# Where in a weight stream groups of four touching ring slots may form: from unit 4 on, not from unit 70

### What is the reference?

```python
def reference(x, mem, rel_bias, w_in, ...):
    mix = hybrid_mixer(...)            # x @ w_in, two attentions, two branch projections, output projection
    x = layer_norm(ALPHA * x + mix, ...)
    x = layer_norm(ALPHA * x + memory_attention(x, mem, mem_w_q, mem_w_k, mem_w_v, mem_w_o), ...)
    x = layer_norm(ALPHA * x + peer_ffn(x, peer_w_query, peer_sub_keys, peer_u, peer_v), ...)

def hybrid_mixer(x, w_in, ...):
    proj = x @ w_in
    y_nsa = nsa_attention(...) @ w_branch_nsa
    y_mla = mla_attention(...) @ w_branch_mla
    mg = jax.nn.sigmoid(proj[..., OFF_MERGE:]).reshape(B, T, N_BRANCHES, D)
    return (mg[:, :, 0] * y_nsa + mg[:, :, 1] * y_mla) @ w_mix_out
```

### Which lines change?

The first unit at which a group of four may form is 4; it was the unit behind the last of `ckv`, 70. The other conditions of the allocator stay (slots open, freed within 7 units of the oldest, last used at least 8 units ago).

```diff
-QUADS_FROM, QUADS_TO = LAST["ckv"] + 1, LAST["mix3"]
+QUADS_FROM, QUADS_TO = 4, LAST["mix3"]
```

### What does the profiler show before the change?

One profiled execution on the slowest core, in us unless ns is written; L12 is line 12 of the kernel. 1 busy time (PEld: TensorE's weight loads), 2 busy tenths in 40 slices (PEclk: granted clock), 3 DMA queues, 4 the chain that ended last, 5 costly groups with the idle time before them and its releaser, 6 DMA issues.

```text
span 802.4 us, 7400 instructions; the slowest of 8 cores (799.6 to 802.4 us)
## 1 busy us (share of the span) xinstructions
PE 523.8 (65%) x3160; PEld 238.5 (30%) x3160; DVE 214.0 (27%) x509; ACT 66.0 (8%) x171; POOL 47.3 (6%) x47
## 2 busy tenths in 40 slices
PE   1999988887994866745788967286656333322333
PEld 1865763333431322221256522023322000000000
DVE  2101000012102211110200010043585953444435
ACT  0000000002002210100100000001112100000001
POOL 1010000000000000000000000000020221121400
PEclk9999999997997887886889999797885555555555
DMA  8999999999999999999999999999999999999994
GB/s 251 341 333 338 339 328 339 342 337 341 339 350 342 334 344 344 343 344 337 340 347 344 339 341 343 338 341 339 341 340 342 342 345 337 345 340 339 345 337 133
DMA packets 19279, 267.24 MB, mean 333 GB/s; under 512 B 3158, under 2 KB 4011, under 8 KB 4912
## 3 DMA queue, kind: packets, MB, share of 16 engines
q1 hardware_dynamic: 13264, 198.95, 72.7%
q0 software_dynamic: 5408, 67.65, 24.6%
q10 hardware_dynamic: 576, 0.18, 0.1%
HBM read 266.50 MB, written 0.28 MB: 332 GB/s over the span
## 4 chain that ended last, share of the span: by engine, by line
DMA 66%; PE 29%; DVE 2%; ACT 1%; issue 1%; another core or an unknown queue 1%; SPq 0%; DVEq 0%; POOLq 0%
DMA t_ring<-stream 47%; DMA t_ring<-peer_uv,t_experts 14%; PE acc L551 9%; PE big L586 7%; DMA t_ring<-peer_uv,t_last_halves 5%; PE big L599 4%; PE big L743 2%; PE big L900 2%; DVE t_ring L1370 1%; PE att L634 1%; PE fold L540 1%; PE acc L888 0%; PE att L854 0%; PE big L663 0%
## 5 line engine op out<-in xcount | busy, mean ns | idle before, releaser
L900 PE MATMUL big<-t_ring,t_diag 128*32 128x512 f32 x256 | 63.0, 1055 | 114.4 <-DVE t_diag L1376 111.2
L551 PE MATMUL acc<-t_ring,t_x_own 128*32 128x512 f32 x528 | 76.0, 677 | 37.7 <-DMA t_ring<-stream 37.7
L1370 DVE CUSTOM_DVE_ANT_0 t_ring<-t_ring,t_x_rep 128x2048 f32<-128x2048 f32 x32 | 73.3, 2291 | 71.8 <-DMA t_ring<-peer_uv,t_experts 70.8
L1070 DVE STREAM_TRANSPOSE t_partial<-acc 128x512 f32<-128x512 f32 (+1 forms) x37 | 25.9, 699 | 204.1 <-PE acc L551 170.9
L1435 POOL DMA_INDIRECT t_ring<-peer_uv,t_experts x30 | 33.0, 1100 | 664.2 <-DVE t_experts L1343 542.5
L900 PEld LDWEIGHTS big<-t_ring,t_diag 128*32 128x32 f32 x256 | 6.9, 140 | 171.0 <-DVE t_diag L1376 162.6
L586 PE MATMUL big<-t_x_all,t_ring 128*128 128x256 f32 x224 | 54.5, 405 | 1.3 <-DMA t_ring<-stream 1.1
L586 PEld LDWEIGHTS big<-t_x_all,t_ring 128*128 128x128 f32 x224 | 45.1, 204 | 11.3 <-issue 2.8
L599 PE MATMUL big<-t_ring,t_x_all 128*128 128x512 f32 x96 | 44.5, 618 | 0.0
L551 PE MATMUL acc<-t_ring,t_o_nsa 128*32 128x512 f32 x128 | 22.3, 788 | 27.3 <-DMA t_ring<-stream 27.3
L551 PE MATMUL acc<-t_ring,t_y_sum 128*32 128x512 f32 x128 | 20.4, 768 | 24.9 <-DMA t_ring<-stream 24.9
(11 more groups left out here) (246 smaller groups left out, 462.0 us busy)
## 6 DMA issues: line engine op xcount, KB each, us to landing
t_ring<-stream SPq DMA_DIRECT2D x43, 2048.0 KB, 35.4
t_ring<-stream SPq DMA_DIRECT2D x21, 4096.0 KB, 34.0
t_ring_mid<-stream SPq DMA_DIRECT2D x5, 1024.0 KB, 34.9
t_ring_flat<-stream SPq DMA_DIRECT2D x5, 1024.0 KB, 36.4
t_ring<-stream SPq DMA_DIRECT2D x4, 1024.0 KB, 25.7
t_x_all<-x_all SPq DMA_DIRECT2D x1, 2048.0 KB, 11.0
t_mem_t<-mem_t SPq DMA_DIRECT2D x1, 2048.0 KB, 28.7
t_ring<-stream SPq DMA_DIRECT2D x1, 896.0 KB, 15.0
```

The lines of the kernel that those rows point to most:

```text
L551: mm = pe.matmul(acc[lit(name) % 2][j * TOK:(j + 1) * TOK, :], tokens[:, GRP * m + j, :], w[:, j * 512:(j + 1) * 512], start=m == 0, stop= ...
L900: mm = pe.matmul(big[1][q * TOK:(q + 1) * TOK, :], diag[:, pair % 2, j, :], rows[:, q * 512:(q + 1) * 512], start=pair + j == 0, stop=pair ...
L1070: dve.transpose(partial[:, n % 2, 0:cols], acc[n % 2][:, 0:cols]).then_inc(acc_taken[n % 2], 1)
L1370: dve.tensor_tensor_reduce(rows, rows, x2_rep[:, :], 1.0, 0.0, ALU.mult, ALU.add, dots[:, pair, j:j + 1]).then_inc(dotted, 1)
```

### How fast was the old version?

| what | value |
|---|---|
| time, median of 3 | 805.64 us |
| the profiled execution: its time / the slowest core's span | 804.21 / 802.4 us |
| spans of the 8 cores | 799.6 to 802.4 us |
| TensorE matmul busy | 523.8 us (65%) |
| bytes moved, mean rate | 267.24 MB, 333 GB/s |
| stream DMAs of 4 MB / 2 MB | 21 / 43 |
| stream DMAs of 1 MB or less | 15 |
| median from issue to landing, 4 MB / 2 MB | 34.0 / 35.4 us |

### What happened to the run time?

Run time stayed within half a per cent, up by 0.2%.

The changed kernel takes 806.67 us (median of 26 runs, 803.96 to 809.01) where the kernel before takes 804.96 us (26 runs, 803.85 to 807.61): ratio 1.002, 95% interval 1.0011 to 1.0029. It is slower by some 1.6 us, 0.2%; the median moved by 1.7 us. The forecast was a small gain, 804.6 us.

The account below looks back on a forecast made before the run. The prediction took the weight stream to bound the kernel. Larger DMAs were to gain 0.7 to 1.3 us, with later issue and landing costing nothing, giving 804.6 us, 8 in 10 between 801.5 and 807.5.

Parts of the forecast that it names:

- The stream bounds the kernel: Weight stream where the change acts: DMA engines busy 0.99 from 20 to 220 us at 338 GB/s; TensorE has slack.
- The larger DMAs move faster: Units 4 to 69: about 40 MB moving as groups of four gain 1.3 us, or 0.7 us on the fairer rate.
- A group of four waits for its fourth slot: At unit 13, waiting for unit 3 instead of 1: 1.9 us later, about 8 us of queue remaining, so no gap.
- Landing later in a lump costs nothing while the queue stays full: Early groups of four: data landing 6 us later together was claimed to cost nothing with a full queue.
- the tail behind `mix3` is issued as before: End of the stream, behind `mix3`: its issue was claimed to be unchanged.
- The sentence on how it could end slower: Early stretch: TensorE holds slots, queue empties once or twice, later groups worsen: 3 us of gaps, 808.5 us; slower 0.14.

### Why was the prediction wrong?

The main cause, as far as the runs go: on the core pairs whose TensorE was granted 0.81 of its clock early in the run, the stream's DMA queue ran dry around 250 us, at the wait for the last of the latent's units (unit 69). An idle stretch of the DMA engines isn't made up later, at least not one of 7 to 10 us on all cores, and the slowest core sets the time. In the changed kernel's profile such cores had 0.9 and 1.3 us of transfers left when the wait ended, where the kernel before had 13.2 us or more at that wait on every core; with the change run again, four of eight cores had 0.0 to 1.3 us. It takes two things. The early groups of four shift the order in which slots come free, so that unit 77 and not unit 78 waits for unit 69, and the queue holds one unit (3 us) less there. And TensorE must be some 9 us late there, which the 0.81 did. Each without the other cost nothing that the times show: the new slot order with one early group kept 9.2 us or more and ran in 0.9994 of before (0.9983 to 1.0005); seven early groups with the old order had two cores at 0.81 with 2.0 and 3.8 us left and ran in 0.9994 (0.9983 to 1.0006).

Step by step:

- The stream bounds the kernel, with the DMA engines busy 0.99 of the time. Right, and it is why a hole counts: in the kernel before with unit 78 held back until unit 75 was used, the DMA engines stood idle for 7.3 to 10.3 us by core, and the kernel took 8.7 us more (1.0106).
- The larger DMAs move faster, 0.7 to 1.3 us in all. This term of the sum was hardly there. The rate of 20 to 220 us went from 338.2 to 338.4 GB/s on average over the cores, 0.1 us of 200, and on one chip seven early groups of four took 808.13 us and one took 808.06 us. (By the times alone a gain of up to 0.17% isn't excluded.) The 338 against 342 GB/s of two stretches had been put down to DMA size, though the stretches differ in more. The amounts behind the term were near enough: 36 of the 66 units move as early groups of four, not 40, and 66 units are 69 MB (204 us at 338 GB/s), not 66; that changes it by 0.1 us.
- A group of four waits for its fourth slot, about 2 us at unit 13, with 8 us still queued. Right: 2.2 us later, 9.4 us left on that core.
- Landing later in a lump costs nothing while the queue stays full, and the tail behind `mix3` is issued as before. Right as a condition, and right for the tail. This is the step that failed: the condition was taken as met everywhere from one place and one trace. I checked the queue at unit 13 and not at the waits behind unit 69, where the slot order changes, and I took each core's clock as in the one trace of before, where it was 0.92 or more on every core from 60 to 240 us.
- The sentence on how it could end slower named this mechanism: TensorE holds slots, the queue empties once or twice, groups fall worse later on. It priced it at 3 us on the whole kernel, and slower by over 0.3% had a chance of 0.14. Measured: DMA engines idle for 1 to 6 us between 240 and 270 us on the pairs at 0.81, 1.7 us in the median of the kernel. The time, 806.67 us, lies within the range of 801.5 to 807.5, and 0.2% is within the 0.3% that had 0.60; the direction was missed.

How far the cause is shown. Shown in traces: two cores reached the wait at the same 257.0 us with the same TensorE columns, one in the changed kernel, one with the group at unit 77 alone taken back; the first lost 1.4 MB against the second (4.1 us), and their spans were 807.7 and 803.7 us. On another chip, with 80 units issued ahead of the wait and all early groups kept, the kernel took 0.9994 of before (0.9984 to 1.0003) although all eight cores had 0.81; the changed kernel itself has no time on that chip. What isn't shown by times alone: with the group at 77 taken back the kernel took 1.0007 (0.9994 to 1.0019), beside 1.0009 (0.9995 to 1.0023) for the change on that chip, and those two can't be told apart, nor can the second be told from before. And in the changed kernel's own profile the slowest core (803.5 us) is not one of the two whose queue ran thin (802.7 us): over 28 executions the slowest core was a low-clock one in 17, with 9 expected by chance, so part of the 1.7 us may have another source.

Low-clock cores also lagged by 0.8 to 0.9 us in the kernels with early groups and a longer lead, against 1.7 in the change and 0.2 in the kernel before. A second thin place may be part of it: the group at unit 143 had only 3.3 to 7.0 us queued ahead of it in the kernel before, and where TensorE was granted 0.81 from 430 to 460 us, the DMA share fell to 0.62 there. No run moved that wait.

What stays open is whether the early groups bring on the low clock. Under a whole-run mean of 0.775 were 28 to 31 of 96 cores in each kernel with early groups, 12 of 96 with a single one, and 41 of 280 before. In the profiles, 18 of 40 cores with early groups were put at 0.81 before 100 us (eight of them in one execution), none of 24 with early pairs or a single early group (four of those from 131 us or later). The link is likely, its mechanism wasn't tried, and the chips differ in it as well.

### What carries over to other kernels?

Where a stream bounds a kernel, judge a change of its grouping by the least work left in the queue at any issue, on the core with the slowest TensorE, and not by the busy share of the DMA engines: that share still read 0.99 in kernels that had 1 us left at a wait and in kernels that had 13. Look at every wait of the stream: in the kernel before the thinnest was at 458 us, far behind the one that the change touched. A static allocator must be run through to the end, since an early change moves every later slot. If a wait stands behind a long stretch of TensorE work, have as many units as possible issued before it: with three more MB there (80 units issued, not 77) a core that came as late as 256.0 us had 5.1 us in hand, where one at 257.0 us in the changed kernel had none.

### What did the runs show of the hardware?

- A third granted clock. Besides full and half there were stretches of 0.81, up to 154 us long, with TensorE busy 95 to 98 of 100 us from 90 to 190 us in the kernels with early groups of four. Those that began before 100 us came to both cores of a pair (0 and 1, 2 and 3, and so on), within 10 us of each other, and in four of five profiles left the die's other pair at 0.91 or more on average over 60 to 240 us. The Trainium skill (TensorE: Matmul & The Clock Gate, Part 1: The HAM clock gate) tells of a limiter that takes a whole die to 13/16 once three of its cores run dense matmuls; 13/16 is 0.81, so the level agrees with these traces. The scope agrees in part: in the kernel before all four cores of die 0 were at 0.81 from 456 to 479 us and none of die 1, but in the changed kernel it was two cores of four, 0 and 1 from 89 to 191 us, with 0.93 on average on cores 2 and 3.
- The same kernel differs by chip: before took 804.96, 808.32 and 797.09 us on three, and 55% of its cores ran under a mean clock of 0.775 on the third against 15% on the second.
- From 2 MB to 4 MB a DMA gained next to nothing: 338.2 and 338.4 GB/s on average with 8 cores reading. The Trainium skill (HBM Reference, Specifications) puts a core's share with both cores of a domain streaming at about 358 GB/s; these traces stay below it, at 333 to 346 in stretches of 100 us in which the DMA engines were idle for less than 1 us.
